# A transformer layer with attention and a linear recurrence: attention units in four steps, and the square root by a power on GpSimd

### What does this kernel compute?

```python
def decoder_layer(x, lp, mk, mv, conv_buf, h0, swa_cache):
    x = x + 0.5 * rms_norm(swiglu(rms_norm(x, ln_ffn1_pre), w_ffn1_in, w_ffn1_out), ln_ffn1_post)
    xn = rms_norm(x, ln_mix_pre)
    q_swa, k_swa, v_swa, q_mem, x_rnn, g_rnn = split(xn @ w_in)
    o_swa = swa_prompt(q_swa, k_swa, v_swa, sinks)     # window 128, 8 heads of 64, 2 kv heads
    o_mem = mem_attend(q_mem, mk, mv)                  # 4 heads over 256 memory rows
    u = causal_conv(x_rnn, conv_buf, conv_w, conv_b)   # 4 taps, width 256
    h = rg_lru(u, h0, ...)
    o = concatenate([o_swa, o_mem, h * gelu(g_rnn)]) @ w_out
    x = x + rms_norm(o, ln_mix_post)
    x = x + 0.5 * rms_norm(swiglu(rms_norm(x, ln_ffn2_pre), w_ffn2_in, w_ffn2_out), ln_ffn2_post)

def rg_lru(u, h0, wa, ba, wx, bx, lam):
    r = sigmoid(u @ wa + ba); i = sigmoid(u @ wx + bx)       # block diagonal, 4 blocks of 64
    log_a = -8.0 * r * softplus(-lam)
    a = exp(log_a)
    bt = sqrt(-expm1(2.0 * log_a)) * (i * u)
    h_t = a_t * h_{t-1} + bt_t
```

### What does the change do?

An attention unit had two steps: scores, row maxima and the output product in one, exponentials, normalising and transposes in the other. Now it has four: scores and maxima; the first two exponentials and the output product of an older unit; the other two, the copy of the output and the transposes; normalising and the copy of the transposes. The recurrence is cut finer over these steps. A step of attention now weighs a half where the plan lays events by weight, and a projection 0.8. ScalarE's square root becomes three operations on GpSimd: scale and shift, maximum with 0, and a power with a vector of 0.5. The last residual of a pass uses part of another buffer, its add is an event of its own, and ScalarE's first tanh of a pass waits for the residual before it; a normalisation of the next pass waits for the last one. In the sample tile one small copy moves behind the convolution.

```diff
-NU = 27
+NU = 4 * 13 + 3
...
-RG_STEP = {1: ("conv", 0), 2: ("ub", 0), 3: ("r", 0), 5: ("i", 0), 6: ("a", 0), 8: ("b", 0), 9: ("scan", 0),
-           11: ("conv", 1), 12: ("ub", 1), 13: ("r", 1), 15: ("i", 1), 16: ("a", 1), 18: ("b", 1), 19: ("scan", 1),
-           20: ("hist", 0)}
+RG_AT = [("conv", 1), ("conv2", 3), ("ub", 5), ("r", 8), ("i", 12), ("a", 15), ("a2", 18), ("b", 20), ("iu", 22), ("ab", 23), ("scan", 24), ("o", 25)]
+RG_STEP = {28 * c + n: (st, c) for c in range(2) for st, n in RG_AT}
+RG_LAST = 28 + 25
+def weight(ev):
+    return {"op": 1.0, "S": 1.0, "P": 0.8, "U": 0.5}[ev[0]]
...
@@ plan: where the last residual's parts go, where events are laid
             if s + 1 < len(osub):
-                after, store = (p, "o", s + 1, 0), (p, "o", s + 1, 2)
+                after, add, store = (p, "o", s + 1, 0), (p, "o", s + 1, 1), (p, "o", s + 1, 2)
             elif p < last:
-                after, store = (p + 1, "g", 0, 0), (p + 1, "u", 0, 1)
+                after, add, store = (p + 1, "g", 0, 0), (p + 1, "u", 0, 0), (p + 1, "u", 0, 1)
...
             put(after, "res", job)
+            put(add, "add", job)
...
-                put((p, "g", 0, 16 + 2 * s) if s < 3 else (p, "o", 0, 1), "xn", job)
+                put((p, "g", 0, 16 + 2 * s) if s < 3 else (p, "o", 0, 3), "xn", job)
...
-        upto = (cost[n - n0 + 1] * len(stream)) / cost[-1]
-        while done < len(stream) and done < upto:
+        upto = (cost[n - n0 + 1] * whole) / cost[-1]
+        while done < len(stream) and laid < upto:
             at[n].append(stream[done])
+            laid += weight(stream[done])
...
+    def last_job(p):
+        return ("post", 2 * PASSES[p][0]) + out_subs(p)[-1]
+
+    def tmp_of(job):
+        if job[1] == 1:
+            return tmp1
+        if any(job == last_job(p) for p in range(len(PASSES))):
+            return xnb[:, 0:2, :].rearrange("p a b -> p (a b)").bitcast(F32)
+        return tb[:].rearrange("p a b -> p (a b)")
...
@@ TensorE, unit
-            u = n // 2
-            if n % 2 == 0:
-                if u < 12:
-                    qk(t, u)
-                if 0 <= u - 2 < 12:
-                    pv(t, u - 2)
-            elif 0 <= u - 1 < 12:
+            u, ph = n // 4, n % 4
+            if ph == 0 and u < 12:
+                qk(t, u)
+            if ph == 1 and 0 <= u - 2 < 12:
+                pv(t, u - 2)
+            if ph == 2 and 0 <= u - 1 < 12:
                 ptr(t, u - 1)
...
@@ ScalarE
                 if p and a == 0 and b == 0:
-                    fi_ = PASSES[p - 1][0]
-                    res_done.wait_ge(act, ("post", 2 * fi_) + out_subs(p - 1)[-1])
+                    res_done.wait_ge(act, ("post", 2 * PASSES[p - 1][0]) + out_subs(p - 1)[-2])
...
-            for c in range(4):
+            for c in range(2 * half, 2 * half + 2):
...
+            u, ph = n // 4, n % 4
+            if ph in (1, 2) and u < 12:
+                exps(t, u, ph - 1)
+            if ph == 2 and 0 <= u - 2 < 12:
...
+            if ph == 3 and 0 <= u - 1 < 12:
...
+            elif st == "a2":
                 i = act.activation(out=rg_r, in_=rg_r, func=AF.Exp, scale=rgc[:, 5, c:c + 1], bias=rgc[:, 5, c:c + 1])
                 rg_act.then_inc(i, (t, c, "a2"))
-            elif st == "b":
-                rg_act.wait_ge(act, (t, c, "a2"))
-                i = act.activation(out=rg_r, in_=rg_r, func=AF.Sqrt, scale=-0.25, bias=0.25)
-                rg_act.then_inc(i, (t, c, "b"))
...
                 elif ev[0] == "xn":
+                    if p:
+                        res_done.wait_ge(act, last_job(p - 1))
                     xn(ev[1])
...
@@ VectorE
+        def add(job):
+            pn = rows(job[2])
+            t = tmp_of(job)
             ytmp_done.wait_ge(dve, job)
             x_in[xs_of[job]].wait_ge(dve, job)
             i = dve.tensor_tensor(out=xs(job)[0:pn], in0=xs(job)[0:pn], in1=t[0:pn], op=ALU.add)
...
+            u, ph = n // 4, n % 4
+            if u < 12 and ph == 0:
+                maxes(t, u)
+            if u < 12 and ph == 3:
+                norm(t, u)
...
-            elif st == "scan":
-                rg_act.wait_ge(dve, (t, c, "b"))
+            elif st == "iu":
+                rg_act.wait_ge(dve, (t, c, "i"))
                 i = dve.scalar_tensor_tensor(out=rg_i, in0=rg_i, scalar=1.0, in1=rg_u, op0=ALU.add, op1=ALU.mult)
                 rg_dve.then_inc(i, ("iu", t, c))
+            elif st == "ab":
+                rg_pool.wait_ge(dve, (t, c, 2))
                 rg_dve.wait_ge(dve, ("iu", t, c))
                 i = dve.tensor_tensor(out=rg_i, in0=rg_i, in1=rg_r, op=ALU.mult)
                 rg_dve.then_inc(i, ("b", t, c))
+            elif st == "scan":
...
@@ GpSimd
-                elif ev[0] == "U" and ev[2] == 20:
+                elif ev[0] == "U" and RG_STEP.get(ev[2], ("", 0))[0] == "b":
+                    t, c = ev[1], RG_STEP[ev[2]][1]
+                    rg_act.wait_ge(pool, (t, c, "a2"))
+                    i = pool.tensor_scalar(out=rg_r, in0=rg_r, scalar1=-0.25, scalar2=0.25, op0=ALU.mult, op1=ALU.add)
+                    rg_pool.then_inc(i, (t, c, 0))
+                    rg_pool.wait_ge(pool, (t, c, 0))
+                    i = pool.tensor_scalar(out=rg_r, in0=rg_r, scalar1=0.0, scalar2=None, op0=ALU.max)
+                    rg_pool.then_inc(i, (t, c, 1))
+                    rg_pool.wait_ge(pool, (t, c, 1))
+                    i = pool.tensor_tensor(out=rg_r, in0=rg_r, in1=bass.AP(half, 0, [[1, 128], [0, NT]]), op=ALU.pow)
+                    rg_pool.then_inc(i, (t, c, 2))
+                elif ev[0] == "U" and ev[2] == RG_LAST:
```

More of the change, by code:

```diff
@@ L154, in plan @@
             if s + 1 < len(osub):
-                after, store = (p, "o", s + 1, 0), (p, "o", s + 1, 2)
+                after, add, store = (p, "o", s + 1, 0), (p, "o", s + 1, 1), (p, "o", s + 1, 2)
             elif p < last:
-                after, store = (p + 1, "g", 0, 0), (p + 1, "u", 0, 1)
+                after, add, store = (p + 1, "g", 0, 0), (p + 1, "u", 0, 0), (p + 1, "u", 0, 1)
             else:
-                after, store = (p, "o", s, 3), (p, "o", s, 3)
+                after = add = store = (p, "o", s, 3)
             put(after, "res", job)
+            put(add, "add", job)
             put(store, "store", job)
@@ L190, in plan @@
     done = 0
+    laid = 0.0
+    whole = sum(weight(ev) for ev in stream)
     for n in range(n0, n1):
-        upto = (cost[n - n0 + 1] * len(stream)) / cost[-1]
-        while done < len(stream) and done < upto:
+        upto = (cost[n - n0 + 1] * whole) / cost[-1]
+        while done < len(stream) and laid < upto:
             at[n].append(stream[done])
+            laid += weight(stream[done])
             done += 1
@@ L274, in emit @@
     neg_half = sb("neg_half", [128, 1])
+    half = sb("half", [128, 1])
     stat = sb("stat", [128, 2, 16, 3])
@@ L392, in emit @@
     rg_dve = sig("rg_dve")
+    rg_pool = sig("rg_pool")
     hist = sig("hist")
@@ L480, in sec_loads @@
             nxt = tile_next(t)
-            if n == 24:
+            if n == NU - 6:
                 out.append(("post", 1, t, 0))
@@ L1061, in proj, with exps @@
             proj_act.then_inc(i, (what, t))
-        def exps(t, u):
+        def exps(t, u, half):
             kind, a, jp = UN[u]
@@ L1073, in exps @@
             c0 = 128 if kind == "swa" and blk(t, a) == 0 else 0
-            if kind == "swa":
+            if kind == "swa" and half == 0:
                 i = act.activation(out=st[:, 2, :], in_=st[:, 1, :], func=AF.Exp)
                 exp_done.then_inc(i, (t, u, "s"))
-            for c in range(4):
+            for c in range(2 * half, 2 * half + 2):
                 sc = ps[:, SB[c // 2], (c % 2) * 256 + c0:(c % 2 + 1) * 256]
@@ L1082, in unit @@
         def unit(t, n):
[L1083 to L1086, removed]
-                    pv_mm.wait_ge(act, (t, u - 2))
[L1088 to L1101, removed]
+            u, ph = n // 4, n % 4
+            if ph in (1, 2) and u < 12:
+                exps(t, u, ph - 1)
+            if ph == 2 and 0 <= u - 2 < 12:
+                kind, a, jp = UN[u - 2]
+                pv_mm.wait_ge(act, (t, u - 2))
+                c0 = 2 * jp if kind == "swa" else 4
+                i = act.activation(out=omixT[:, c0:c0 + 2, a * 128:(a + 1) * 128], in_=halves(ps[:, OB, 0:256]), func=AF.Copy)
+                o_done.then_inc(i, (t, u - 2))
+            if ph == 3 and 0 <= u - 1 < 12:
+                kind, a, jp = UN[u - 1]
+                pt_mm.wait_ge(act, (t, u - 1))
+                if u - 1 > 0:
+                    pv_mm.wait_ge(act, (t, u - 2))
+                h0 = 1 if kind == "swa" and blk(t, a) == 0 else 0
+                i = act.activation(out=PT[:, h0:2], in_=psT[:].rearrange("p (h c q) -> p h c q", h=2, c=4)[:, h0:2], func=AF.Copy)
+                pt_done.then_inc(i, (t, u - 1))
             st, c = RG_STEP.get(n, ("", 0))
@@ L1240, in res @@
             pn = rows(ti)
```

(30 more changed lines are left out.)

### Where does the old version spend its time?

How to read it: one execution, slowest core, us unless ns; L and a number is a source line. 1 busy time by engine, 2 the same in 40 slices (tenths; PEclk the granted TensorE clock), 3 DMA queues, 4 the chain that set the end, 5 groups by cost and what they waited for, 6 DMA issues and landing times.

```text
span 2679.8 us, 38849 instructions; the slowest of 8 cores (2649.0 to 2679.8 us)
## 1 busy us (share of the span) xinstructions
PE 2451.4 (91%) x13150; PEld 1128.3 (42%) x13150; DVE 1225.7 (46%) x2129; ACT 1030.0 (38%) x2168; POOL 195.9 (7%) x476
## 2 busy tenths in 40 slices
PE   6999969899989989998969998999999999899998
PEld 2434324444444444444434444444444444444443
DVE  3333223653465364446424356436544643654342
ACT  4221123552563264346323256336434542642111
POOL 1000000010001000000101000100010010000000
PEclk9999989999999999999979999999999999999999
DMA  9989797777865636634597453652655345556531
GB/s 225 213 165 209 160 235 207 213 214 222 193 232 188 237 107 222 220 132 189 185 268 223 153 225 134 229 209 88 237 213 197 133 174 213 192 149 242 197 134 65
DMA packets 94208, 512.10 MB, mean 191 GB/s; under 512 B 14160, under 2 KB 14576, under 8 KB 53632
## 3 DMA queue, kind: packets, MB, share of 16 engines
q1 hardware_dynamic: 86048, 460.70, 49.5%
q0 software_dynamic: 7248, 47.32, 12.2%
q10 hardware_dynamic: 720, 1.61, 0.2%
HBM read 487.80 MB, written 93.20 MB: 217 GB/s over the span
## 4 chain that ended last, share of the span: by engine, by line
PE 67%; DMA 10%; DVE 9%; ACT 7%; issue 5%; SPq 1%; DVEq 0%; POOL 0%; ACTq 0%; POOLq 0%
PE ps L619 36%; PE ps L660 15%; PE ps L741 5%; PE ps L719 4%; ACT arena L1079 4%; DMA x_mid<-xsb 3%; DMA xsb<-x_mid 3%; PE ps L631 2%; DMA arena<-swa_kT 1%; PE psT L601 1%; DVE ust L1327 1%; DMA xsb<-x_prompt 1%; DVE arena L1381 1%; DVE arena L1358 1%; PE psT L779 1%
## 5 line engine op out<-in xcount | busy, mean ns | idle before, releaser
L619 PE MATMUL ps<-xF,ring 128*128 128x512 bf16 x5280 | 1225.9, 387 | 33.2 <-DVE tb L1260 24.5
L619 PEld LDWEIGHTS ps<-xF,ring 128*128 128x128 bf16 x5280 | 511.2, 99 | 660.3 <-issue 115.0
L660 PE MATMUL ps<-ring,gT 128*128 128x512 bf16 x2640 | 604.4, 383 | 2.8 <-DMA ring<-scr_ff 2.7
L1006 ACT ACTIVATE tb<-ps 128x512 f32<-128x512 f32 x352 | 210.6, 599 | 622.5 <-PE ps L619 568.8
L1260 DVE SCALAR_TENSOR_TENSOR tb<-tb,ps 128x512 f32<-128x512 f32 x352 | 241.2, 685 | 445.1 <-ACT tb L1006 444.6
L660 PEld LDWEIGHTS ps<-ring,gT 128*128 128x128 bf16 x2640 | 254.4, 99 | 302.8 <-issue 19.2
L1265 DVE TENSOR_TENSOR gT<-tb,ps 128x512 bf16<-128x512 f32 x330 | 227.0, 688 | 167.7 <-PE ps L619 141.0
L985 ACT ACTIVATE junk<-ps 128x1024 bf16<-128x1024 f32 (+1 forms) x99 | 101.5, 1025 | 373.5 <-PE ps L660 286.0
L1550 POOL TENSOR_SCALAR stat<-stat 128x1 f32<-128x1 f32 (+1 forms) x200 | 45.9, 230 | 2105.9 <-ACT junk L966 1117.8
L1079 ACT ACTIVATE arena<-ps,ust 128x256 bf16<-128x256 f32 (+1 forms) x384 | 175.4, 472 | 21.7 <-DVE ust L1338 21.6
L741 PE MATMUL ps<-xM,wmix 128*128 128x512 bf16 x704 | 166.4, 379 | 1.1 <-DVE arena L1247 1.1
(11 more groups left out here) (191 smaller groups left out, 1658.8 us busy)
## 6 DMA issues: line engine op xcount, KB each, us to landing
ring<-scr_ff SPq DMA_DIRECT2D x238, 1024.0 KB, 7.7
xsb<-x_mid SPq DMA_DIRECT2D x96, 512.0 KB, 5.8
xsb<-x_prompt SPq DMA_DIRECT2D x64, 512.0 KB, 6.1
x_mid<-xsb SPq DMA_DIRECT2D x48, 512.0 KB, 6.3
wmix<-scr_mi SPq DMA_DIRECT2D x18, 1024.0 KB, 10.4
wmix<-scr_mo SPq DMA_DIRECT2D x18, 1024.0 KB, 9.2
ring<-w_ff POOLq DMA_DIRECT2D x17, 1024.0 KB, 15.1
scr_ff<-ring SPq DMA_DIRECT2D x17, 1024.0 KB, 23.8
```

The source lines that it names most:

```text
L619: m = pe.matmul(ps[:, k, :], lhsT=w[:, kc, c0:c0 + 128], rhs=x[:, kc, :], start=kc == 0, stop=kc == 7)
L660: m = pe.matmul(ps[0:pn, pk + half, :], lhsT=lt, rhs=out_piece(n)[:, fc % 4, half * 512:(half + 1) * 512], start=fc == 0, stop=fc == NFC - 1)
L1006: i = act.activation(out=tb[:, k, :], in_=ps[:, banks_at.get(("g",) + key, 0), :], func=AF.Tanh, scale=0.5)
```

### What were the times without the change?

| | |
|---|---|
| runs | 2676.66, 2689.03, 3033.26 us |
| profiled execution | 2681.37 us, span of its slowest core 2679.8 us |
| TensorE busy | 2451.4 us, 91% |
| VectorE, ScalarE, GpSimd busy | 1225.7, 1030.0, 195.9 us |
| mean granted TensorE clock | 0.973 on the core shown, 0.973 to 0.981 on all |
| the 16 square roots | start from 488.1 to 2357.7 us |

### Faster or slower?

The kernel now needs 41.4% more time.

The kernel after took 3969.8 us in the median of four runs. In some executions of either kernel the cores of a die show a lower granted clock and take longer, and all times from here on are of the other executions: of the kernel after these took 3796.68 and 3798.73 us, 3797.7 on average. The kernel before took 2676.66, 2689.03 and 2689.51 us beside it, 2685.1 on average. The ratio is 1.414, with a 95% interval of 1.405 to 1.424.

The account below looks back on a forecast made before the run. TensorE was taken as the bound, busy 2451.4 of 2679.8 us, with at most 228 us to win. 2680 less 20 at the passes' borders and 55 inside attention gave about 2605 us, range 2550 to 2700.

Parts of the forecast that it names:

- The named other side: Slower case: GpSimd's power takes some 20 us, VectorE stands 12 us, 16 times; about 135 us more, 2740 us; slower 0.18.
- three steps: Time from the power's start on GpSimd until VectorE wants its result, about 7.5 us.
- TensorE's banks: Four banks that hide 3 to 4 us of each VectorE stand at the product with the power.
- The sum of the gains: 20 us at the passes' borders plus 55 us inside attention, taken off 2680 us.
- The borders' wait: At the passes' borders TensorE waits 30.1 us in 15 pieces for VectorE's gate product; 20 us counted as won.
- waits for the exponentials in the score matmuls: Inside attention, 19.1 and 17.9 us; with about 30 us of smaller waits, 67 us, of which 55 counted as won.
- the 16 at the root: ScalarE's table loads for the square root, 1.28 us each, all claimed to go.
- the 12 at the exponential: ScalarE's table loads at attention's exponential, most of them claimed to go.

### Why was the prediction wrong?

The prediction was 2605 us, from 2680, with a range of 2550 to 2700 and 0.64 on faster. The change measured 3797.7 us, 1.414 times the kernel before.

**The main cause: a power on GpSimd costs 0.159 us for each element of a partition, 82 us over 512, sixteen times.** With a product in its place, on the same operands and with the same waits, which leaves out the root, the operation took 1.05 us and the kernel 2602.3 us. Nothing else differs between that kernel and the changed one, so the 1195 us between them are the power's. TensorE stood 1329 us (3797.2 less 2468.3 busy) with the power and 166 us (2596.9 less 2430.5) with the product.

**The step that failed is the price of the power.** The prediction had the row: 577 ns for a power over one element, 230 ns for a scalar operation over one, and it bounded the power over 512 elements by 1 and 178 us. That bound held. It then took the difference of 347 ns to be "mostly start-up and a few ns an element". No row said so. The kernel had the power at one size only, and one size can't part start-up from repetition. Powers over 64, 256 and 512 columns took 10.56, 41.17 and 81.98 us: 0.36 us of start-up and 0.159 us for each element.

**The range left out what its own bound allowed.** The named other side took a power of 20 us and came to 2740 us, which already lies outside the range. By the same arithmetic the bound of 178 us leads to (178 - 7.5 - 3.5) x 16, some 2670 us more than the 2605. With a term that spans a factor of 178, a range 150 us wide rests on a guess; it should have been wide, or the chance of slower much larger.

**How the loss goes up with the power was right in kind.** The prediction had a fixed time of each power hidden, 7.5 us of three steps and 3 to 4 us that TensorE's banks hide, and all beyond it lost. With the power over 64, 256 and 512 columns 2.7, 33.3 and 74.7 us a power were lost. Of the operation 7.3 to 7.9 us were hidden, 1.05 of which the product in its place hides too. So the 11 us were 3 to 4 too many: VectorE stood at the product already 4.7 us after the power had started (81.98 us less a mean wait of 77.3), not 7.5.

**It saw one path of two.** Only VectorE's wait for the product was priced. With the power on a scratch buffer that nobody read, and the root on ScalarE, the kernel still took 3586 us, 979 more than without the power. GpSimd also computes each norm's reciprocal root, in program order, and those stood behind the long power: ScalarE's normalisation waited 803.2 us and VectorE's residual product 403.6 us for them, against 20.4 and 140.1 us without the power. In the changed kernel VectorE stood at such a norm, and not at the product with the root, in two of the 16 powers. So a later place for the product with the root would not have saved the change.

**The sum of the gains came out, in part by luck.** With the square root put back on ScalarE and the rest kept, the kernel took 2607.2 us, 74 us less than the 2680.8 of the kernel before beside it; the prediction had 75. The borders' wait of TensorE for the gate's product fell from 30.1 to 9.3 us, 21 us for the 20 that were forecast; with the product in the power's place it was 16.6 us, 12.8 of them in one wait. Its waits for the exponentials in the score matmuls fell from 37.0 to 5.5 us. Not all was gain: its wait at the norms' transposes for the copy of the attention's transposes grew from 5.1 to 22.1 us. And about 18 of the 74 us were no wait at all. The prediction held that only TensorE's waits could shrink, but its busy time for the same 13150 matmuls fell from 2444 to 2426 us (means of the six cores of each kernel whose traces hold them all), and the cores' granted clocks were 0.979 to 0.987 instead of 0.973 to 0.981. What raised the clock was not tested.

**What the root's move could have won is small.** The kernel before had 53 table loads of 1283 ns. In the new layout 46 were left with the root on ScalarE and 21 without it. The prediction had the 16 at the root and most of the 12 at the exponential go: 8 of those 12 stayed, and it was 12 of the 14 at the feed-forward's tanh that went. The 25 loads and 10 us of square roots are 42 us of ScalarE's time, yet the kernel with a product in the power's place was only 5 us faster than that with the root on ScalarE, with overlapping intervals. ScalarE was busy 38 to 39% of the span there, so most of these loads lay where it had time. The Trainium skill, "ScalarE: Activation LUTs", section "Table sets: the hidden batching unit", has an exponential followed by a square root cost two loads, about 5.3 us together. The traces here show two loads of 1.28 us, 2.57 us together, with 0.3 us of idle time in all before the 16 at the root; the measurement decides. The Trainium skill, "ScalarE: Activation LUTs", section "Rules for kernel authors", calls ScalarE the only option for a square root. Here GpSimd's power computed it too, but in 82 us against 0.63, so the advice holds.

### What carries over to other kernels?

Before an elementwise function goes to another engine, its price for each element has to come from two sizes; a row of one element only bounds the slope, here at 0.35 us an element where it was 0.159. An engine with spare time is no free place: what stands in its queue behind a long operation waits as well, and here small norm operations carried four fifths of the loss even when nobody waited for the long one's result. A change of several parts should be timed in parts: here the rest of the change gained 74 us and the moved square root cost 1190.

### What did the runs show of the hardware?

- At one shape GpSimd's cost differed by function up to 130 times: over 128x512 values in f32 the power took 81.98 us, the product with the same column 1.05, scale and shift 0.63 and the maximum with 0 1.51. VectorE's product of this shape took 0.69 us. The Trainium skill, "GPSIMD Engine Reference", section "Engine selection", puts elementwise work with two inputs at about twice VectorE's time on GpSimd; here the product took 1.5 times VectorE's and the power 118 times, and the measurements decide.
- TensorE's granted clock was 0.50, the lower of its two levels (1.2 GHz), while it stood from 520 to 580 us, and stayed there for the first matmuls after the stop:

```profile
584.00:586.00 2.00, 0.00 (x0) 0.00 (x0) 1.89 (x5) 0.00 (x0) 0.00 (x0) 0.50 0.00 0
586.00:588.00 2.00, 1.57 (x10) 1.13 (x11) 2.00 (x5) 0.00 (x0) 0.00 (x0) 0.50 0.00 0
588.00:590.00 2.00, 2.00 (x6) 0.73 (x5) 1.79 (x6) 0.14 (x2) 0.00 (x0) 0.50 0.45 66
590.00:592.00 2.00, 2.00 (x10) 0.88 (x9) 1.78 (x4) 2.00 (x10) 0.00 (x0) 0.99 0.85 205
```
These are stretches of the kernel after, with the columns of the earlier windows. The matmuls from 586.4 to 590 us ran at 0.50, and from 590 us at 0.99. TensorE's busy time was 37.8 us longer with the power than with the product (2468.3 to 2430.5), 2.4 us for each of 16 stops. Even if all of it is put down to the restarts, they are a small part of the 74.7 us that a power costs.
